# An expert layer's gathers, summed one at a time instead of in pairs

**Profiler page.** One profiled execution on the slowest core, in us unless ns is written; L12 is line 12 of the kernel. 1 busy time (PEld: TensorE's weight loads), 2 busy tenths in 40 slices (PEclk: granted clock), 3 DMA queues, 4 the chain that ended last, 5 costly groups with the idle time before them and its releaser, 6 DMA issues.

```text
span 1675.0 us, 14692 instructions
## 1 busy us (share of the span) xinstructions
PE 1150.7 (69%) x4344; PEld 440.3 (26%) x4344; DVE 1144.6 (68%) x2628; ACT 554.2 (33%) x1682; POOL 670.0 (40%) x578
## 2 busy tenths in 40 slices
PE   6999999966877876756556565566565655565554
PEld 3675356622222222211111111111111111111111
DVE  6898562474666666677677677777677777767744
ACT  4435422241333333343232334323322332323232
POOL 1533200113444443445455444444545544444441
PEclk9999999988999999977777777876777777878777
DMA  8960021389899999999999999999999999999995
GB/s 349 365 228 31 1 89 63 108 295 356 350 426 426 427 426 427 426 427 425 427 409 427 426 411 426 418 424 400 425 413 427 427 421 426 427 424 423 427 421 248
DMA packets 86560, 599.70 MB, mean 358 GB/s; under 512 B 9840, under 2 KB 10096, under 8 KB 17488
## 3 DMA queue, kind: packets, MB, share of 16 engines
q0 software_dynamic: 74880, 545.29, 78.0%
q1 hardware_dynamic: 11600, 53.47, 8.6%
HBM read 593.22 MB, written 2.10 MB: 355 GB/s over the span
## 4 chain that ended last, share of the span: by engine, by line
DMA 37%; PE 29%; DVE 17%; ACT 8%; POOL 4%; issue 4%; POOLq 0%; DVEq 0%; ACTq 0%; SPq 0%
DMA arena<-in_uv,arena 36%; PE ps L1104 15%; DVE arena L1467 8%; POOL arena L475 4%; ACT arena L695 3%; DVE arena L1163 3%; PE ps L1058 2%; PE ps L772 2%; PE ps L1016 2%; ACT arena L687 2%; PE ps L877 1%; ACT arena L682 1%; PE ps L885 1%; PE ps L876 1%; PE ps L1073 1%
## 5 line engine op out<-in xcount | busy, mean ns | idle before, releaser
L1104 PE MATMUL ps<-arena 128*64 128x512 f32 x2048 | 676.8, 797 | 486.4 <-ACT arena L695 486.0
L475 POOL DMA_INDIRECT arena<-in_uv,arena x512 | 601.7, 1175 | 861.7 <-PE ps L1104 633.2
L1467 DVE CUSTOM_DVE_ANT_0 arena<-arena 128x1024 f32<-128x1024 f32 x512 | 625.8, 1226 | 248.6 <-DMA arena<-in_uv,arena 241.9
L1104 PEld LDWEIGHTS ps<-arena 128*64 128x64 f32 x2048 | 153.0, 167 | 911.0 <-ACT arena L695 689.2
L682 ACT ACTIVATE arena<-arena 128x2 f32<-128x2 f32 x256 | 52.1, 203 | 870.8 <-DVE arena L1467 870.5
L695 ACT ACTIVATE arena<-arena 128x64 f32<-128x64 f32 x512 | 150.3, 340 | 0.6 <-ACT arena L687 0.6
L687 ACT ACTIVATE arena<-arena 128x1 f32<-128x1 f32 x512 | 123.0, 287 | 10.6 <-ACT arena L682 0.4
L1058 PE MATMUL ps<-arena 128*128 128x512 f32 (+1 forms) x256 | 118.8, 592 | 0.0
L1163 DVE CUSTOM_DVE_ANT_0 arena<-arena 128x1024 f32<-128x1024 f32 x48 | 66.8, 1447 | 2.2 <-DMA arena<-in_ada 2.0
L1058 PEld LDWEIGHTS ps<-arena 128*128 128x128 f32 x256 | 46.2, 199 | 71.2 <-issue 64.9
L1445 DVE CAST arena<-ps 128x16 uint32<-128x16 f32 x32 | 5.6, 175 | 80.3 <-PE ps L1080 80.3
(11 more groups left out here) (220 smaller groups left out, 1178.5 us busy)
## 6 DMA issues: line engine op xcount, KB each, us to landing
arena<-in_ada SPq DMA_DIRECT2D x16, 1024.0 KB, 5.7
arena<-in_wpq SPq DMA_DIRECT2D x22, 512.0 KB, 8.3
arena<-in_win SPq DMA_DIRECT2D x18, 512.0 KB, 7.2
arena<-in_ada POOLq DMA_DIRECT2D x8, 1024.0 KB, 9.4
arena<-in_uv,arena POOLq DMA_INDIRECT x512, 12.1
arena<-in_wout SPq DMA_DIRECT2D x1, 4096.0 KB, 12.1
arena<-arena SPq DMA_DIRECT2D x13, 256.0 KB, 4.2
arena<-in_x SPq DMA_DIRECT2D x4, 512.0 KB, 7.6
```

The source lines that it names most:

```text
L475: g.indirect_dma_start(ring[m % NB], None, uv_d, bass.IndirectOffsetOnAxis(ap=eidx[:, n % 4, c, j:j + 1], axis=0),).then_inc(rows_in[m % N ...
L1104: last = mm(ps[c * HALF:(c + 1) * HALF, 2 * (t % 2) + half], dg[:, 2 * (p % 2) + c], rows[:, D + half * 512:D + (half + 1) * 512], start=( ...
L1467: v.tensor_tensor_reduce(out=rows, in0=rows, in1=twice[t][:, c], scale=1.0, scalar=0.0, op0=ALU.mult, op1=ALU.add, accum_out=adot[:, n % 4 ...
```

**Starting point.**

- median of 3 runs: 1677.61 us (1674.48 to 1678.5)
- the profiled execution: 1676.82 us, span 1675.0 us
- PE, DVE, ACT, POOL busy: 69%, 68%, 33%, 40% of the span
- gathers (queue q0): 545.29 MB, 78.0% of the 16 DMA engines' span
- granted TensorE clock, mean: 0.851

**Task.**

```python
def peer(h, w_peer_q, sub_keys_1, sub_keys_2, expert_u, expert_v):
    ...                                    # blocks of 128 tokens, 8 heads
    top_s, pos = lax.top_k(cand_s, 16)     # 16 of 16384 experts per token and head
    eidx = jnp.take_along_axis(cand_i, pos, axis=-1)
    gates = jax.nn.softmax(top_s, axis=-1)
    u = expert_u[eidx]
    a = jnp.einsum('phkd,pd->phk', u, xb).astype(jnp.float32)
    w = (gates * jax.nn.gelu(a, approximate=False)).astype(xb.dtype)
    return jnp.einsum('phk,phkd->pd', w, expert_v[eidx])
...
y = peer(h, ...)
x = x + gt2 * rmsnorm(y, g_post_ffn[l])
```

**Patch.** Every gather now goes through gelu, weight, diagonal and sum alone. The two halves of its v row (512 columns each) go to the two column groups, so a tile's sum lies in PSUM as: partitions 0 to 63 the first 512 columns, 64 to 127 the last 512, and one bank for each half of the tokens. The residual x is brought to this layout by 16 copies of 128 KB on the SyncE queue, in four rounds each of which waits for the one before; they stand ahead of the query weights' loads in that queue. The final norm squares the two banks apart and adds the halves' sums of squares by a small matmul; the output is written in two DMAs per tile.

```diff
-        spare = at(O_JUNK, D)
-        h2 = [spare if t == 2 else twice[t][:, 1] for t in range(NT)]
+        h2 = [at(O_JUNK, D) if t == 2 else twice[t][:, 1] for t in range(NT)]
+        spare = at(O_X + 3 * D, 2, 512)
+        xs = [at(O_X + (t - 1) * D if t else O_JUNK, 2, 512) for t in range(NT)]
+        gain = at(O_BC + 3 * D, 512)
...
+            sp.wait_ge(copied[2], 64)
+            for t in range(NT):
+                if t:
+                    sp.wait_ge(moved, 64 * t)
+                for half in range(2):
+                    for c in range(2):
+                        sp.dma_start(xs[t][half * HALF:(half + 1) * HALF, c],
+                                     X[c * HALF:(c + 1) * HALF, t, half * 512:(half + 1) * 512]).then_inc(moved, 16)
 
             for i in range(2 * PH):
                 h, half = (i // 2 + EARLY) % PH, i % 2
...
                     if m >= NB:
-                        pool.wait_ge(pairs_summed, (m - NB) // 2 + 1)
+                        pool.wait_ge(rows_summed, m - NB + 1)
...
-            def pair(n, j):
-
-                p = n * PAIRS + j
-                act.wait_ge(dots_done, 2 * p + 2)
-                tell(a.activation(agelu[:, n % 4, j], adot[:, n % 4, j], ACT.Gelu), gelu_done)
...
+            def weigh(n, g):
+
+                m, j, c = n * GATHERS + g, g // 2, g % 2
+                act.wait_ge(dots_done, m + 1)
+                tell(a.activation(agelu[:, n % 4, j, c:c + 1], adot[:, n % 4, j, c:c + 1], ACT.Gelu), gelu_done)
+                if g == 0:
                     act.wait_ge(gates_ready, n + 1)
+                act.wait_ge(gelu_done, m + 1)
+                tell(a.activation(wexp[:, n % 4, j, c:c + 1], agelu[:, n % 4, j, c:c + 1], ACT.Copy,
+                                  scale=gates[:, n % 4, j, c:c + 1]), weight_done)
...
+                if m >= 4:
+                    act.wait_ge(rows_summed, m - 3)
+                act.wait_ge(weight_done, m + 1)
+                tell(a.activation(dg[:, m % 4], fold, ACT.Copy, scale=wexp[:, n % 4, j, c:c + 1]), diag_ready)
 
             def square_sums(t):
...
+                for c in range(2):
+                    tell(a.activation(spare[:, c], ps[:, 2 * (t % 2) + c], ACT.Square, accum_out=ssh[:, t, c:c + 1]),
+                         squares_ready)
+
+            def root_sums(t):
+                act.wait_ge(squares_summed, t + 1)
+                tell(a.activation(sdh[:, t], ps[:, 4, 0:2], ACT.Sqrt, scale=1.0 / D, bias=eps), ssf_ready)
...
+            def expert(n, g):
+
+                m, t, c = n * GATHERS + g, n // PH, g % 2
+                pe.wait_ge(diag_ready, m + 1)
...
+                rows = ring[m % NB]
                 for half in range(2):
...
+                    last = mm(ps[half * HALF:(half + 1) * HALF, 2 * (t % 2) + c], dg[:, m % 4],
+                              rows[:, D + half * 512:D + (half + 1) * 512],
+                              start=(n % PH == 0 and g < 2), stop=(n % PH == PH - 1 and g >= GATHERS - 2),
+                              skip_group_check=True)
+                last.then_inc(rows_summed, 1)
+
+            def sum_squares(t):
+                pe.wait_ge(half_evac, 2 * PH)
+                pe.wait_ge(squares_ready, 2 * t + 2)
+                mm(ps[:, 4, 0:2], both.rearrange("p a b -> p (a b)"), ssh[:, t], start=True,
+                   stop=True).then_inc(squares_summed, 1)
...
-                for j in range(PAIRS):
-                    expert_pair(n, j)
...
+                for g in range(GATHERS):
+                    expert(n, g)
...
                     if n < PH:
-                        for k in (2 * j, 2 * j + 1):
-                            query_step(2 * n + k // KD, k % KD)
+                        query_step(2 * n + g // KD, g % KD)
+            sum_squares(NT - 1)
...
             def finish(t):
 
                 dve.wait_ge(ssf_ready, t + 1)
...
+                link(v.reciprocal(rstdh[:, t], sdh[:, t]))
+                for c in range(2):
+                    link(v.scalar_tensor_tensor(out=spare[:, c], in0=ps[:, 2 * (t % 2) + c], scalar=rstdh[:, t, c:c + 1],
+                                                in1=gain, op0=ALU.mult, op1=ALU.mult),
+                         sums_taken if c else dve_step)
+                link(v.tensor_tensor(xs[t], xs[t], spare, ALU.add), out_ready)
```

More of the change, by code:

```diff
@@ L245, in build @@
         dg, onehot = at(O_DIAG, 4, HALF), at(O_DIAG + 4 * HALF, 2, TOPK, TOPK)
-        fold = at(O_DIAG + 4 * HALF + 512, HALF)
+        both = at(O_DIAG + 4 * HALF + 512, 2, HALF)
+        fold = both[:, 0]
+        ssh, rstdh = small_buf(2 * NT).rearrange("p (t c) -> p t c", t=NT), small_buf(2 * NT).rearrange("p (t c) -> p t c", t=NT)
+        sdh = small_buf(2 * NT).rearrange("p (t c) -> p t c", t=NT)
         perm_in, c_in, cols_in, const_in, up_in = (sem("perm_in"), sem("c_in"), sem("cols_in"),
@@ L299, in build @@
                                                          sem("weight_done"), sem("diag_ready"))
-        pairs_summed, sums_taken, fold_ready = sem("pairs_summed"), sem("sums_taken"), sem("fold_ready")
+        rows_summed, sums_taken, fold_ready = sem("rows_summed"), sem("sums_taken"), sem("fold_ready")
         rope_ready, tinv_done = sem("rope_ready"), sem("tinv_done")
+        squares_ready, squares_summed, moved = sem("squares_ready"), sem("squares_summed"), sem("moved")
         ssf_ready, out_ready, out_written = sem("ssf_ready"), sem("out_ready"), sem("out_written")
@@ L419, in _ @@
                 sp.wait_ge(out_ready, t + 1)
-                sp.dma_start(out_d[t * P:(t + 1) * P, :], X[:, t]).then_inc(out_written, 16)
-            sp.wait_ge(out_written, 16 * NT)
+                for half in range(2):
+                    sp.dma_start(out_d[t * P:(t + 1) * P, half * 512:(half + 1) * 512].rearrange("(c q) d -> q c d", c=2),
+                                 xs[t][half * HALF:(half + 1) * HALF]).then_inc(out_written, 16)
+            sp.wait_ge(out_written, 32 * NT)
         @block.gpsimd
@@ L620, in _ @@
                 act.wait_ge(bc_done, u + 1)
-                tell(a.activation(bcast[:, u // 2, (u % 2) * 512:(u % 2 + 1) * 512], ps[:, 4 + u % 4],
-                                  ACT.Copy), bc_evac)
+                if u < 6:
+                    tell(a.activation(bcast[:, u // 2, (u % 2) * 512:(u % 2 + 1) * 512], ps[:, 4 + u % 4],
+                                      ACT.Copy), bc_evac)
+                else:
+                    rows = slice((u - 6) * HALF, (u - 5) * HALF)
+                    tell(a.activation(gain[rows], ps[rows, 4 + u % 4], ACT.Copy), bc_evac)
             def copy_mixT(t):
@@ L676, in exp_top @@
                                   accum_out=tsum[:, n % 4:n % 4 + 1]), topk_exp)
-            def pair(n, j):
-                p = n * PAIRS + j
-                act.wait_ge(dots_done, 2 * p + 2)
-                tell(a.activation(agelu[:, n % 4, j], adot[:, n % 4, j], ACT.Gelu), gelu_done)
-                if j == 0:
-                    act.wait_ge(gates_ready, n + 1)
[L685 to L689, removed]
-                    act.wait_ge(fold_ready, 1)
[L691 to L696, removed]
+            def weigh(n, g):
[3 more added lines that the diff above has]
+                if g == 0:
+                    act.wait_ge(gates_ready, n + 1)
+                act.wait_ge(gelu_done, m + 1)
+                tell(a.activation(wexp[:, n % 4, j, c:c + 1], agelu[:, n % 4, j, c:c + 1], ACT.Copy,
+                                  scale=gates[:, n % 4, j, c:c + 1]), weight_done)
+                if m == 0:
+                    act.wait_ge(fold_ready, 1)
+                if m >= 4:
+                    act.wait_ge(rows_summed, m - 3)
+                act.wait_ge(weight_done, m + 1)
+                tell(a.activation(dg[:, m % 4], fold, ACT.Copy, scale=wexp[:, n % 4, j, c:c + 1]), diag_ready)
@@ L698, in square_sums @@
             def square_sums(t):
-                act.wait_ge(pairs_summed, (t + 1) * PH * PAIRS)
+                act.wait_ge(rows_summed, (t + 1) * PH * GATHERS)
                 if t == 0:
-                    act.wait_ge(copied[2], 64)
+                    act.wait_ge(moved, 64 * NT)
                 else:
                     act.wait_ge(out_ready, t)
-                b0 = 2 * (t % 2)
-                link(a.activation(spare.rearrange("p (a b) -> p a b", a=2), ps[:, b0:b0 + 2], ACT.Square,
-                                  accum_out=ss[:, t:t + 1]))
@@ L708, in square_sums @@
-                link(a.activation(sd[:, t:t + 1], ss[:, t:t + 1], ACT.Sqrt, scale=1.0 / D, bias=eps),
-                     ssf_ready)
+                for c in range(2):
[4 more added lines that the diff above has]
+                tell(a.activation(sdh[:, t], ps[:, 4, 0:2], ACT.Sqrt, scale=1.0 / D, bias=eps), ssf_ready)
@@ L725, in _ @@
             exp_top(1)
-            pair(0, 0)
+            weigh(0, 0)
+            weigh(0, 1)
             square_y(3)
-            pair(0, 1)
+            weigh(0, 2)
```

(61 more changed lines are left out.)

**Estimate beforehand.** The gathers' transfers were taken to bound the kernel from the expert stage's second unit on. 1677.6 + 11 (late query matmuls) - 2 (middle) - 2 (finer release elsewhere) - 1 (tail) = 1683.6, stated as 1683 us, range 1671 to 1692.

**Outcome.** Slower: a run takes 1.3% more time than it did.

The changed kernel took 1699.06 us (1697.94 to 1699.79), the one before 1677.59 us: a ratio of 1.0131, 95% interval 1.0118 to 1.0144, so 21.5 us slower.

The account below looks back on a forecast made before the run.

Parts of the forecast that it names:

- The direction: Whole kernel: slower than before, chance 0.5; within 0.3% 0.3, faster 0.2.
- the main mechanism: Before the query matmuls: copies of x ahead of the weight loads start them 9 to 16 us late, likeliest 11.
- how long the copies take: SyncE queue: 3 to 4.5 us to land, 6 to 7.5 us a round, 24 to 30 us for four.
- Each round waiting for the one before: SyncE queue ahead of the query weights: four chained rounds put the first weight load at 403 to 409 us.
- The copies' bytes: Before the query matmuls: 2 MB, 5 us at 427 GB/s, falling mostly inside the delay.
- Finer release: Ring slots freed one gather earlier: about 2 us before 400 and between 416 and 440 us, 0 to 4 in the middle.
- the middle: Expert stage from the second unit on: DMA engines always busy, so freeing slots earlier gains 0 to 4 us, likeliest 2.
- The prediction's case for the other side: Around the query matmuls: copies land quickly, weights come in time, starved stretches and dips refill; about 1668 us; faster 0.2.
- The tail: After the last dot product: fewer matmuls save about 2 us, extra norm steps return about 1, net gain 1 us.

**Why the prediction was wrong.**

The kernel was forecast at 1683 us, between 1671 and 1692, and took 1699.06 us. The direction and the main mechanism were right, the size was not. The times of each kernel's trace, in us, show it (the copies are the 16 copies of x, which the change puts ahead of the query weights' loads in the SyncE queue; the first column is the start of the 32 query matmuls that follow the first unit of 16 gathers; the next gather can't go out before they end):

| kernel | query matmuls start | end | next gather | from there to the last dot product | span |
|---|---|---|---|---|---|
| before | 400.50 | 415.46 | 421.50 | 1238.7 | 1675.0 |
| changed | 424.51 | 440.90 | 442.43 | 1239.6 | 1696.1 |
| changed, without the copies of x | 395.74 | 409.74 | 411.27 | 1240.4 | 1666.1 |
| changed, copies spread behind later weight loads | 395.65 | 410.72 | 412.25 | 1254.6 | 1681.3 |
| before, with the copies added | 426.90 | 443.90 | 450.68 | 1239.1 | 1704.5 |
| before, with copies not chained | 424.64 | 441.53 | 448.26 | 1239.5 | 1702.4 |

**Main cause.** The 16 copies of x stand ahead of the query weights' loads, so the first load was issued at 420.50 us instead of 379.23 and the query matmuls began 24.0 us later than before, while all eight slots of the gathers' ring were held and the DMA engines ran dry (96 GB/s between 420 and 440 us). Against the changed kernel without the copies it is 28.8 us, and taking the copies out saved 29.7 us: that kernel took 1667.99 us, 8.2 us less than the kernel before beside it, where the changed kernel took 21.5 us more. The kernel before took 1704.71 us with the same copies added (and one wait of ACT for them, much later), 28.5 us more than the 1676.18 us that it took beside it.

**The step that failed: how long the copies take.** The prediction took 3 to 4.5 us from the issue of a copy to its landing, 6 to 7.5 us for a round, 24 to 30 us for four, and a start 9 to 16 us late. The landing time was a median over copies most of which ran while the DMA engines were partly idle. Here the copies met gathers of 1 MB, eight more of them issued between 379 and 396 us: three rounds had landing waits of 14.05, 11.37 and 8.08 us, and with issues all four held the queue for 42.5 us. The weight load behind them was quicker than assumed, 3.97 us and not 6 to 8.5. The delay was 24.0 us (net of 4.8 us by which the first unit ends sooner) where 11 was put in the sum: 13 of the 16 us by which the forecast fell short. The trace of before had the warning, since the same DMA engines had full queues from 380 us on (385 GB/s at a share of 1.01 between 380 and 400 us), and its own weight loads took up to 14.9 us to land.

**Each round waiting for the one before** was given as a reason for the delay. It isn't one: in the kernel before, the same copies issued back to back in 11 us still put the query matmuls at 424.64 us and the time at 1702.48 us, since the weight load behind them took 33.5 us. The Trainium skill, page "DMA: Bandwidth & Descriptors", section "Queues, rings and completion order", says that each DMA engine takes its queues in turn, one packet at a time. The trace of that kernel agrees: between 391 and 413 us, with work in both queues, the engines moved 834 packets of the gathers and 832 of the SyncE queue, but 6.05 MB of the one and 1.36 MB of the other. So the SyncE queue had 62 GB/s, and the 2.6 MB of the copies and the first weight load would take 42 us at that, an estimate; they took 44.7 us from the first issue to the load's landing. In the same way a copy of 128 KB landed in 13.4 us (median of a round) beside gathers in full queues, while copies of 256 KB had landed in 4.5 us (median) where the engines had less to do.

**The copies' bytes** were priced at 5 us (2 MB at 427 GB/s) and said to hide in the delay. Spread into a stretch where the engines are full, they cost 13.4 us (1681.38 us against 1667.99 without them), as the gathers beside them fell from 421 to 385 GB/s too. In the changed kernel, where they run ahead of the query matmuls, no separate charge for them shows: the time from the next gather to the last dot product is 1239.6 us, within 1 us of the two kernels without copies (1238.7 and 1240.4 us).

**Finer release** (a slot free after each gather and not after each pair) was put at 0 to 4 us in the middle and 2 us around the query matmuls. In the middle it was worth nothing: 1238.7 us in pairs and 1240.4 us singly, a stretch in which the DMA engines are full in both. Around the query matmuls it was worth 10.2 us (next gather at 411.27 instead of 421.50 us): 4.8 us because the first unit ends sooner, 1.0 us in the query matmuls, and 4.5 us because a slot comes free 1.5 us after the query matmuls and not 6.0 us. Singly, the first gather's diagonal is ready before they end and only four matmuls are left; in pairs, the second gather's dot product stands behind a DVE step that waits for PE, and ACT's work and eight matmuls come behind that. That the gain lay where DMA starves was seen; its size was put at a fifth. The whole change without the copies gained 8.2 us, a ratio of 0.9947 (0.993 to 0.9963). The prediction's case for the other side, about 1668 us with the weights in time and starved stretches refilled, is what this kernel took; but the sum gave finer release 2 us there.

**The tail** (the end behind the last dot product) was to give back about 1 us. From the last dot product's start to the end it was 14.8 us before and 14.1 us after, so this held.

The spans then add up: 24.0 us of later start, 1.4 us of longer query matmuls, 4.5 us back from the faster first slot, 0.9 us in the middle, 0.7 us back at the tail: 21.1 us, the difference of the two spans.

**Left open:** why gathers slow down beside copies inside the on-chip memory. The runs show the rate, not which resource the two share, and none has these copies with larger packets.

**What to carry to other kernels.**

When DMA engines have full queues, take the landing time of a small transfer from transfers issued in such a stretch, and ask first what stands behind it in its queue: here the copies ahead of the weights cost 30 us, and the waits between the copies nothing that shows. A queue of small packets beside a full queue of large ones moves far fewer bytes: here 62 GB/s of 337. Freeing buffers sooner pays only where the bounding engine runs dry, and there the first slot after a long block of other work is what counts. A copy that rearranges on-chip data isn't charged by its bytes alone: in a stretch bound by DMA its 2.1 MB cost 13.4 us, 2.7 times what they would take at the full rate, and more where it delays something.

**What the hardware showed that was not expected.**

- With work in both queues the 16 DMA engines served the gathers' queue and the SyncE queue packet for packet (834 and 832 in 22 us), whatever the bytes in them (6.05 and 1.36 MB).
- Copies within the on-chip memory take away more than their bytes: with 16 full DMA engines the total rate fell from 427 to 387 GB/s over 20 us with four copies of 128 KB, and to 336 to 338 GB/s (391 to 413 us) where 16 of them had been issued back to back, against 425 GB/s in the same stretch without them. The Trainium skill, page "DMA: Bandwidth & Descriptors", section "Where 436 GB/s comes from", puts the ceiling of the on-chip memory's ports at 435 GB/s and says that copies within it are bound by that side. The 427 GB/s of the gathers lies just under it; no run here shows whether a copy uses those ports twice.
- PE busy rose by 93 us and ACT by 130 us, at no cost that shows in the time. The sum's matmuls went from 797 to 835 ns on average, with a mean granted clock of 0.812 against 0.851; the changed kernel without the copies had 0.816 and still was the fastest of all (1667.99 us).
- After 28.46 us in which PE did nothing, at a granted clock of 0.50 (1.2 GHz), the 32 query matmuls took 16.39 us, and 17.00 and 16.89 us after pauses of 25.97 and 23.81 us; in the three kernels without such a pause they took 14.00, 14.96 and 15.07 us.
